# Value rows' scaling and sample sums in every second unit, and unit 15 ahead of the last head's key turn

### Which function is being tuned?

```python
f = lbh + (1.0 - lbh) * jax.nn.sigmoid(fp); logf = jnp.log(f); kk = 1.0 - f
S_new = (jnp.exp(b_last)[..., None] * S
         + jnp.einsum('bshk,bshv->bhkv', kc * jnp.exp(b_last[:, None] - bc), vc))
o = jnp.einsum('bthk,bhkv->bthv', qc * jnp.exp(bc), S) + jnp.einsum('btsh,bshv->bthv', scores, vc)
```

### What was edited?

`outer(p)` moves from units 17, 18, 19, 20 to 18, 20, 22, 24, and `sample_states(p)` from 18, 19, 20, 21 to 19, 21, 23, 25. On TensorE, `slot(SLOTS + 1)` comes after unit 15 in place of after unit 14. No instruction is added or left out.

```diff
-OUTER0, SCORE0 = U_Q + 5, U_OG + 4
+SCORE0 = U_OG + 4
+OUTER_AT = (U_OG + 2, U_OG + 4, U_OG + 6, U_LY + 4)
...
             for p in range(NH // 2):
-                side.setdefault(OUTER0 + p, []).append(lambda p=p: outer(p))
+                side.setdefault(OUTER_AT[p], []).append(lambda p=p: outer(p))
...
             for p in range(NH // 2):
-                side.setdefault(OUTER0 + 1 + p, []).append(lambda p=p: sample_states(p))
+                side.setdefault(OUTER_AT[p] + 1, []).append(lambda p=p: sample_states(p))
...
-            side = {U_Q + 1: [lambda: slot(SLOTS)], U_Q + 2: [lambda: slot(SLOTS + 1)], U_Q + 4: [lambda: slot(SLOTS + 2)], ...
+            side = {U_Q + 1: [lambda: slot(SLOTS)], U_Q + 3: [lambda: slot(SLOTS + 1)], U_Q + 4: [lambda: slot(SLOTS + 2)], ...
```

More of the change, by code:

```diff
@@ L1504, in _ @@
                 slot(i)
-            side = {U_Q + 1: [lambda: slot(SLOTS)], U_Q + 2: [lambda: slot(SLOTS + 1)], U_Q + 4: [lambda: slot(SLOTS + 2)], U_OG + 2: [turn_queries], U_GB: [turn_gelu], U_GB + 1: [out_heads], U_PB + 1: [turn_out], U_PA: [turn_end_keys],
+            side = {U_Q + 1: [lambda: slot(SLOTS)], U_Q + 3: [lambda: slot(SLOTS + 1)], U_Q + 4: [lambda: slot(SLOTS + 2)], U_OG + 2: [turn_queries], U_GB: [turn_gelu], U_GB + 1: [out_heads], U_PB + 1: [turn_out], U_PA: [turn_end_keys],
                     U_PA + 2: [lambda: turn_mixed(0)], U_WO: [lambda: turn_mixed(1)]}
```

### Where does the old version spend its time?

The page is one execution under the profiler, slowest core; times in us unless marked ns, Lnnn a source line. Parts: engine busy times, 40 slices in busy tenths (PEclk is TensorE's granted clock), DMA queues, the critical chain, the costliest instruction groups (busy, mean ns, idle before and its releaser), DMA issues.

```text
span 383.9 us, 5113 instructions; the slowest of 8 cores (382.3 to 383.9 us)
## 1 busy us (share of the span) xinstructions
PE 366.2 (95%) x1792; PEld 261.1 (68%) x1792; DVE 319.5 (83%) x488; ACT 265.1 (69%) x370; POOL 55.9 (15%) x106
## 2 busy tenths in 40 slices
PE   1999999999999999999999999999989999999993
PEld 1888878888888888866655668665655555655562
DVE  2898406789889699979899999899888999989983
ACT  4974431676373665369998997987787878788771
POOL 0008200232132142049200000000000000000010
PEclk9999999999999999999999999999969999999998
DMA  6996532302001912199999987999999999999840
GB/s 185 347 308 214 180 113 109 110 2 109 0 2 70 295 76 108 45 281 308 341 325 343 342 301 249 303 337 360 301 329 347 331 347 347 333 359 346 302 172 29
DMA packets 15075, 89.31 MB, mean 233 GB/s; under 512 B 2030, under 2 KB 2414, under 8 KB 4938
## 3 DMA queue, kind: packets, MB, share of 16 engines
q1 hardware_dynamic: 14266, 85.50, 66.3%
q0 software_dynamic: 784, 3.49, 2.8%
HBM read 87.08 MB, written 1.90 MB: 232 GB/s over the span
## 4 chain that ended last, share of the span: by engine, by line
PE 81%; ACT 6%; issue 6%; DVE 4%; DMA 1%; POOL 1%; SPq 0%; DVEq 0%; ACTq 0%; POOLq 0%
PE bank L1411 32%; PE bank L1349 20%; PE gra L1561 8%; PE bank L1288 6%; PE gra L1288 3%; PE gix L1288 3%; ACT wh L544 3%; PE bank L1441 1%; PE gra L1387 1%; PE gix L1387 1%; DMA raw<-in_w 1%; PE bank L1374 1%; PE gra L1466 1%; ACT conv_mem L716 1%; ACT whs L544 1%
## 5 line engine op out<-in xcount | busy, mean ns | idle before, releaser
L336 DVE TENSOR_TENSOR wl<-raw,wh 128x1024 fp32r<-128x1024 f32 (+1 forms) x56 | 62.1, 1143 | 19.1 <-ACT wh L544 19.1
L544 ACT ACTIVATE wh<-raw 128x1024 fp32r<-128x1024 f32 (+1 forms) x56 | 53.1, 990 | 22.4 <-PE bank L1349 16.8
L1411 PE MATMUL bank<-wh,turned 128*66 128x512 f32 x168 | 54.6, 408 | 0.9 <-DVE turned L1183 0.9
L1349 PE MATMUL bank<-xgh,wh 128*128 128x512 f32 x96 | 39.3, 409 | 0.0
L1349 PE MATMUL bank<-xgh,wl 128*128 128x512 f32 x96 | 37.5, 390 | 0.0
L1349 PE MATMUL bank<-xgl,wh 128*128 128x512 f32 x96 | 37.4, 390 | 0.0
L1411 PEld LDWEIGHTS bank<-wh,turned 128*66 128x66 f32 x168 | 23.4, 142 | 16.9 <-issue 2.8
L1411 PE MATMUL bank<-wl,turned 128*66 128x512 f32 x84 | 34.0, 404 | 0.0
L1411 PE MATMUL bank<-whs,turned 128*66 128x512 f32 x104 | 32.6, 394 | 0.0
L336 DVE TENSOR_TENSOR wls<-raw,whs 128x1024 fp32r<-128x1024 f32 x24 | 28.3, 1218 | 4.2 <-ACT whs L544 4.2
L544 ACT ACTIVATE whs<-raw 128x1024 fp32r<-128x1024 f32 x24 | 24.1, 1052 | 9.0 <-PE gix L1288 3.7
(11 more groups left out here) (282 smaller groups left out, 885.7 us busy)
## 6 DMA issues: line engine op xcount, KB each, us to landing
raw<-in_wts SPq DMA_DIRECT2D x36, 1024.0 KB, 11.0
late<-in_wts SPq DMA_DIRECT2D x14, 1024.0 KB, 11.8
xt<-in_wts SPq DMA_DIRECT2D x13, 1024.0 KB, 13.6
V<-in_wts SPq DMA_DIRECT2D x7, 1024.0 KB, 14.3
vv<-in_wts SPq DMA_DIRECT2D x3, 1024.0 KB, 15.1
xt<-in_xt SPq DMA_DIRECT2D x8, 256.0 KB, 7.3
raw<-in_w SPq DMA_DIRECT2D x8, 256.0 KB, 7.7
spare<-in_wts SPq DMA_DIRECT2D x2, 1024.0 KB, 8.6
```

The source lines that it names most:

```text
L336: return eng.tensor_tensor(l[:, c0:c1], raw_unit(u)[:, c0:c1], h[:, c0:c1].bitcast(F32), SUB)
L544: act(split_halves(u)[0][:, c0:c1], raw_unit(u)[:, c0:c1], AF.Copy).then_inc(E("hi_ready"), 1)
L1349: o = mm(main_bank(i), w[:, cols], x[:, k], start=k == 0 and n == 0, stop=k == KT - 1 and n == 2)
L1411: o = mm(bank[0:M], x[:, k], w[:, kk * width:(kk + 1) * width], start=start and kk == 0 and n == 0, stop=stop and kk == 3 and n == 2)
```

### How fast was the old version?

| | |
|---|---|
| Time, median of 3 runs | 385.41 us (384.95 to 387.85) |
| The profiled execution's own time | 385.63 us |
| Span of the slowest core in the profile | 383.9 us (cores 382.3 to 383.9) |
| Granted TensorE clock, cores | 0.986 to 0.994 of full speed |
| Busy, share of the span | PE 95%, DVE 83%, ACT 69%, POOL 15% |
| 196 to 202 us, busy of 6.00 us | PE 5.40, DVE 6.00, ACT 5.95 |
| 202 to 208 us, busy of 6.00 us | PE 5.09, DVE 6.00, ACT 4.39 |

### Faster or slower?

The edit cost 0.84% of the run time.

The changed kernel took 389.37 us (median of 7 runs, 387.50 to 390.80); the kernel before took 385.41 us (median of 7 runs). The ratio is 1.0084 with a 95% interval of 1.0055 to 1.0114. That is about 3.2 us (0.0084 x 385.4); the two medians are 3.96 us apart, a ratio of 1.0103, which lies in the same interval. The prediction's range ended at 387.8 us.

The account below looks back on a forecast made before the run. TensorE was taken to bound this part. Removed waits (-1.5 us) and the turn (+1.0) leave 0.5 us gained by unit 23; the last score product's wait makes it about 1 us lost: 386.3 us, range 384.3 to 387.8.

Parts of the forecast that it names:

- Both old waits would go: Before the second and third score product: TensorE's waits of 0.6 and 0.9 us on VectorE's level products vanish, gaining 1.5 us.
- the sum: Whole change: -1.5 + 1.0 leaves 0.5 us gained by unit 23; the last score product's wait makes about 1 us lost.
- The turn moved behind unit 15 costs about 1 us: At unit 15's low half: TensorE waits 1.45 us in place of 0.43, the turn following; about 1.0 us lost.
- The last sums delay the last score product: Units 24 and 25: two more sums and ScalarE's scaling delay that product by roughly 1.2 to 1.5 us, whatever was gained before.
- The shift stays: After the last score product: the weight stream is again TensorE's alone, so the delay of roughly 1.2 to 1.5 us remains.
- The way to the other side: VectorE and ScalarE run ahead, last score product not late, unit 15's half sooner: both old waits pure gain, 384.0 us.

### Why the prediction had the direction right and the size wrong

**The main cause.** The change put the last pair of scalings and sums ahead of the level product that releases the last score product. TensorE, which had waited nowhere there, then waited 1.91 us. About half of the loss is that the schedule behind unit 12 is 1.45 us longer; the other half is that TensorE's granted clock can fall behind this wait, on some cores, and the slowest of eight sets the time. The changed kernel stood at a ratio of 1.0084 (95% interval 1.0055 to 1.0114) to the kernel before. With the wait filled by eight unused products of 2.0 us in all, and the late product as late as ever, the ratio was 1.0044 (1.0032 to 1.0056) and the clock 1.00 in that stretch on all eight cores. These intervals just touch, so the halves are rough. The same filling in the changed kernel with the last head's key turn put back ahead of unit 15 took the ratio from 1.011 (1.0078 to 1.0142) to 1.0027 (1.0010 to 1.0044), and there the intervals lie well apart. With the last pair moved one unit on in the changed kernel, so that the last score product had no wait, the ratio was 1.0014.

**Both old waits would go: right.** TensorE had waited 0.6 and 0.9 us ahead of the second and third score product. After the change it waits at neither. At the score product behind unit 23 it was 0.5 us ahead of the kernel before, as the sum had it (42.2 in place of 42.7 us after unit 12's first product).

**The turn moved behind unit 15 costs about 1 us: right, but it isn't what decides.** The wait ahead of unit 15 was forecast at 1.45 us in place of 0.43 and came to 1.60 us. Moved alone in the kernel before, the turn cost 0.2% (386.66 against 386.04 us), since a later wait took up part of it. With the turn put back in the changed kernel the time was no better, 390.27 us: TensorE came about 1.1 us earlier to the last score product, waited for it as long or longer (1.90 to 2.84 us), and the clock fell on seven of eight cores.

**The last sums delay the last score product: right.** The forecast was a delay of 1.2 to 1.5 us, in spite of what had been gained before. From the first product of unit 12 to the head products seven cores needed 65.9 to 66.0 us, against 64.5 to 64.7 us before: about 1.45 us. The sum rounded this down to about 1 us and so to 386.3 us; taken as it stood, it gives 386.6 to 386.9 us. Where the forecast said two sums, the trace shows one right ahead of that product's release (1.14 us), and 0.7 us more of idling on VectorE behind ScalarE's scaling. The level product that had been read as ended at 219.28 us ends at 219.36 by its row (218.94 + 0.42), just ahead of TensorE's start at 219.43: no slack, as was said.

**"The shift stays", with TensorE's stream behind it as before: this step failed.** The prediction counted a wait as its own length and took the stream behind it at the old speed. On the slowest core of the profiled execution the products behind the wait started 0.43 us apart for a time, in place of 0.23 us. From unit 12 to the head products that core needed 67.5 us, 1.5 us more than the seven others, which had waited just as long. With the turn put back, six cores lost 1.5 us between the last score product and the head products, and one lost 3.0 us. Missing from the sum was thus a term of about 1.5 us: the ratio falls by 0.0084 - 0.0044 = 0.0040 when the wait is filled, and 0.0040 x 386 us is 1.5 us. Without it the change would have stayed within the forecast's range: 1.0044 x 385.41 us is 387.1 us. It also wasn't asked what one slow core of eight does: in the seven executions of the changed kernel the lowest mean clock of a core lay between 0.978 and 0.990, while the best core of the same execution had 0.996 or 0.997.

**What the clock did.** Ahead of every fall in this stretch TensorE had idled 1.90 to 2.84 us at the last score product; the fall came on one of eight profiled cores of the changed kernel and on seven of eight with the turn put back, so the same wait need not bring it. On one core it did not fall behind 2.31 us, on three it fell behind 1.90 or 1.91 us. What decides between the cores stays open. In the six other kernels, with that wait filled, shorter or absent, no core's clock fell in that stretch. Nor did it fall behind the 1.6 us ahead of unit 15, on any of the 32 profiled cores that had this wait. But this sets no safe length: in 277 to 293 us, behind waits of at most 0.9 us with small products between them, all eight cores of the kernel before show 0.79 or 0.89.

The other executions, for which only each core's mean clock over the whole kernel is on record, fit this. In 40 executions of the kernel before, on two chips, no core's mean was under 0.986. In the changed kernel one or two cores were under it in four of seven executions, and these took 389.37 to 390.80 us; the other three took 387.50 to 388.42 us. With the turn put back it was four of four. With the wait filled it was none of ten, and with the turn put back and the wait filled none of nine. In the three kernels whose last score product waited for 0.85 us at most, it was one of thirty. In which stretch the clock fell in the executions without a profile isn't shown.

On the core that fell after the change, the products behind the wait start 0.43 us apart, and from 225.85 us on 0.23 us. The Trainium skill, page "TensorE: Matmul & The Clock Gate", section "What's actually happening", says that a gate passes either the full 2.4 GHz or half of it, by how busy the array has been recently; the trace agrees, with these two distances and a single one in between (0.37 us) where the clock rises. The same page, section "Wait — 56ns, not 53.3ns?", gives 426.7 ns between products of 512 columns at 1.2 GHz; the trace agrees, with 0.43 us. For the full clock it gives 215.7 ns; here the rows start 0.23 us apart, and the measurement decides.

**The way to the other side.** The prediction named 384.0 us if the last score product weren't late. With the last pair one unit on and the turn put back, six profiled cores gained 0.6 us, but the kernel took 386.35 us against 386.04 us, a ratio of 1.0017 (0.9996 to 1.0038): one core fell 2.4 us behind the median. Over its ten executions the median core ended 0.8 us earlier than in the kernel before, the slowest 0.4 us later. So the gain reaches the typical core and is lost on the slowest; why is open.

### What carries over to other kernels?

When side work is moved to a later place, look for the product whose release had no slack there (here the level product's last part ended at 219.36 us and TensorE began at 219.43 us): a balance that removes two short waits can build one long one. Price a TensorE wait by its length and by what the clock may do behind it, and on eight cores by the worst of them. To tell the two apart, fill the wait with products that nobody needs, and see that the late product stays as late: then what the time gives back was the clock, and what stays is the schedule.

### What was not expected?

Eight useless products made a kernel faster, by its ratio to the kernel before on the same chip: 1.0027 in place of 1.011 with the turn put back, and 1.0044 in place of 1.0084 in the changed kernel. Removing a wait of 1.6 us earlier in the same stretch did not make it faster (390.27 us, 1.011 in place of 1.0084, with intervals that overlap): the later wait was as long or longer, and the clock fell on seven cores in place of one. And a gain of 0.6 us on six profiled cores did not show in a time that the slowest of eight sets.
